# Six of eight experts of a routed layer: token rows fetched by indirect DMA and turned by transposes, in place of a selection by matmul

## The chip, the cores and the metric

The kernel runs on one core of a Trainium2 chip. The metric is the time of one execution on the device in microseconds (us). TensorE (PE in the profile) does the matmuls, ScalarE (ACT) and VectorE (DVE) the elementwise work, GpSimd (POOL) small work and some DMA issues, and SyncE (SP) issues the loads of the weights.

## The reference

Two blocks of two layers each work on 256 tokens of 1024 features in fp32. The change touches one part, the mixture of eight experts at the end of the first block:

```python
probs = softmax(ht @ router)               # 256 tokens, 8 experts
vals, idx = top_k(probs, 2)
gates = (vals / sum(vals)) spread over 8 columns
for e in range(8):                         # w_gate, w_up: 1024 x 2048, w_down: 2048 x 1024
    out += gates[:, e:e+1] * ((silu(ht @ w_gate[e]) * (ht @ w_up[e])) @ w_down[e])
```

Each token has two experts. Where no expert has over 128 tokens, an expert's tokens fit one tile of 128 rows, and the kernel computes only these.

## The kernel before, in words

**Weights.** All weights of the network are one stream of slabs of 1 MB (128 partitions x 2048 fp32). SP loads them into six buffers (`raw`, L561). For each slab ScalarE makes a rounded copy (`whi`, L788) and VectorE the remainder (`wlo = raw - whi`, L1414); both planes have three buffers (`SPLIT = 3`). A product in this precision is three matmuls (L2264 to L2266: whi by the operand's high plane, wlo by its high plane, whi by its low plane). SP may load a slab over an older one when VectorE has made the older one's remainder; ScalarE may write a plane when TensorE has used the slab three before it.

**The experts.** `routed` (one on each engine) walks through the eight experts with `each_expert`: expert 0, a loop of three turns with an odd and an even expert each, and expert 7. An expert's body has the steps k = 2 to 25, one slab each. Step k on ScalarE and VectorE prepares slab k + 2 (`ahead`) and then does the small work of step k, while TensorE multiplies slab k. Of three steps in a row two are "up" slabs (gate and up projection of 256 hidden columns, `up_a` and `up_b`) and one is a "down" slab. So k = 2, 5, 8, 11, 14, 17, 20, 23 are `up_a`, and k = 23 to 25 belong already in part to the next expert: at k = 23 TensorE starts the next expert's first up slab and so needs that expert's whole operand.

**The operand.** Experts go in pairs: while the odd expert of a pair runs, the operands of the next pair are made. VectorE writes the selection matrices (`choose_pair`, L1819: `pick`, 128 x 256 of zeros and ones for each of two token tiles) at k = 3 and 6 (`PICK_AT`). TensorE multiplies the token rows (two planes, `rows_hi` and `rows_lo`) by them (`gather`, L2825, 16 matmuls of 256 columns for four of the eight feature tiles) after the slab's products at k = 8 and again at k = 15 (`GATHER_AT`). ScalarE reads the two experts' tiles out of `acc` over the four steps that follow (`operand`, L902) and VectorE the low plane of the even expert two steps later (`operand`, L1838). The fourth of these frees the `acc` banks for the second gather (`xg_lo_done`), the eighth lets TensorE start the next expert. The odd expert's planes are split later (`ODD_AT`).

Each engine works strictly in its written order; semaphores join the engines. TensorE's wait in `gather` and the wait for `xg_lo_done` at k = 23 stand in front of everything TensorE does later.

**The results** of the experts go to a buffer in memory (`y_rows`) and come back at the end by four indirect DMAs of 128 rows of 4 KB, issued by GpSimd (L698).

Of the kernel before, what the change touches and what calls it, by code (L numbers as in the profile page):

```python
# [27 lines left out]
P = 128  # L28
SEQ = 256
NT = SEQ // P  # L30
D = 1024
# [19 lines left out]
GROUPS = 8  # L51
PER_GROUP = SSM_HEADS // GROUPS
TAPS = 4
GATHER_AT = (8, 15)
PICK_AT = (3, 6)
BACK_AT = (13, 15, 18, 20)
CHOSEN_AT = (5, 8, 10, 11, 13)
ODD_AT = (6, 9, 12, 15)
# [5 lines left out]
def program(nc, a, out):  # L64
    ctx = ExitStack()
    with ctx:
# [312 lines left out]
        yg_hi_done, y_half = sem("yg_hi_done"), sem("y_half")  # L379
        odd_hi_done, odd_lo_done = sem("odd_hi_done"), sem("odd_lo_done")  # L380
        iota_i = area(8832, P).bitcast(I32)
        router_loaded, router_split, router_logits = sem("router_loaded"), sem("router_split"), sem("router_logits")
        router_shift, router_exp, router_done = sem("router_shift"), sem("router_exp"), sem("router_done")
        rank_ready, router_copied, router_tokens = sem("rank_ready"), sem("router_copied"), sem("router_tokens")
# [225 lines left out]
        def _(pool):  # L610
# [70 lines left out]
            for f in stages_used:  # L681
                if f.kind == "router":
                    for e in range(EXPERTS):
                        pool.memset(rank8[:, :, e:e + 1], float(EXPERTS - e)).then_inc(rank_ready, 1)
                    pool.memset(r_ones, 1.0)
                    pool.memset(r_tri, 1.0)
                    pool.iota(iota_i, pattern=[[1, P]], base=0, channel_multiplier=0)
                    pool.drain()
                    pool.tensor_copy(iota, iota_i)
                    pool.affine_select(out=r_tri, in_=r_tri, compare_op=ALU.is_ge, fill=0.0, base=0, pattern=[[1, P]],  # L690
                                       channel_multiplier=-1)
                    pool.drain().then_inc(route_const, 1)
                if f.kind == "ffn" and f.gates is not None:
                    pool.wait_ge(back_ready, 1)
                    pool.wait_ge(y_stored, 16 * EXPERTS)
                    for t in range(NT):
                        for n in range(2):
                            pool.indirect_dma_start(y_back[t][n], None, y_rows[:, :],  # L698
                                                    bass.IndirectOffsetOnAxis(ap=back_row[:, 2 * t + n:2 * t + n + 1], axis=0),
                                                    bounds_check=(EXPERTS - 1) * P - 1, oob_is_err=False).then_inc(y_gathered, 16)  # L700
# [705 lines left out]
        def _(dve):  # L1406
# [424 lines left out]
            def routed(f):  # L1831
                C = f.C
                v, g0 = V_FFN, KT

                def operand(q, kt, base=2):
                    if kt % 2 == 0:
                        dve.wait_ge(xg_hi_done, 4 * q + kt // 2 + 1)
                    r = dve.scalar_tensor_tensor(xg_lo[0][:, kt * P:(kt + 1) * P], acc[in_pair(kt, 0, base)], col(v, g0 + kt),  # L1838
                                                 xg_hi[0][:, kt * P:(kt + 1) * P].bitcast(F32), ALU.mult, ALU.subtract)
                    if kt % 4 == 3:  # L1840
                        r.then_inc(xg_lo_done, 1)

                def odd_operand(q, n):

                    cs = slice(2 * P * n, 2 * P * (n + 1))
                    dve.wait_ge(odd_hi_done, 4 * q + n + 1)
                    r = dve.tensor_tensor(xg_lo[1][:, cs], xg_odd[:, cs], xg_hi[1][:, cs].bitcast(F32), ALU.subtract)
                    if n == 3:
                        r.then_inc(odd_lo_done, 1)

                def last_result_lo(n):

                    cs = slice(512 * n, 512 * n + 512)
                    dve.wait_ge(yg_hi_done, EXPERTS + n)
                    dve.tensor_tensor(yg_lo[:, cs], acc[:, n], yg_hi[:, cs].bitcast(F32), ALU.subtract).then_inc(yg_lo_done, 1)

                def add_back(t, half):

                    cs = slice(512 * half, 512 * half + 512)
                    dve.wait_ge(y_gathered, 16 * 2 * NT)  # L1860
                    for n in range(2):
                        dve.drain()
                        r = dve.scalar_tensor_tensor(x[:, t, cs], y_back[t][n][:, cs], back_gate[:, t, n:n + 1], x[:, t, cs],
                                                     ALU.mult, ALU.add)
                    r.then_inc(x_ready, (EXPERTS - 1) * NT // 4 + (t + half == 0) * 2)

                def at(k, ex, first, last, pair):
                    kind, c = ffn_kind(f, k, ex)
                    if last and k == 3 * C - 3:
                        half_ahead(f.s0, k, C // 2 * ex, 0)  # L1870
                    elif not (last and k >= 3 * C - 2):
                        ahead(f.s0, k, 0, C // 2 * ex)
                    if first and k in CHOSEN_AT:
                        rows_chosen(CHOSEN_AT.index(k))
                    if kind == "up_b":
                        dve.wait_ge(gu_silu, 2 * (f.c0 + c + 1) + 2 * C * ex)
                        dve.tensor_tensor(h_tok[:, 0, :], gu[:, c % 2, FC:2 * FC], silu_g[:, 0, :], ALU.mult).then_inc(gu_read, 2)
                    if last and k in BACK_AT:
                        add_back(BACK_AT.index(k) // 2, BACK_AT.index(k) % 2)
                    if last and k == 3 * C - 3:  # L1880
                        half_ahead(f.s0, k, C // 2 * ex, 1)
                    t = 0 if first and k == 2 else c + 1 if kind == "down" and k != 3 * C - 1 else None
                    if t is not None:
                        dve.wait_ge(tp_hi, f.h0 + t + 1 + C * ex)
                        hi, lo = hT_spare if last and t == C - 1 else hT
                        dve.tensor_tensor(lo[:, 0:2 * P], tp[:, (f.u0 + t) % 2, 0:2 * P], hi[:, 0:2 * P].bitcast(F32),
                                          ALU.subtract).then_inc(tp_read, 1)
                    if last and k == 3 * C - 2:
                        ahead(f.s0, k, 0, C // 2 * ex)
                    odd, q = pair  # L1890
                    if odd and not last:
                        if k in PICK_AT:
                            choose_pair(q + 1, (PICK_AT.index(k),))
                        for n in range(2):
                            if GATHER_AT[n] + 2 < k <= GATHER_AT[n] + 6:
                                operand(q + 1, 4 * n + k - GATHER_AT[n] - 3)
                    if not odd and k - 1 in ODD_AT:
                        odd_operand(q, ODD_AT.index(k - 1))

                for kt in range(KT):  # L1900
                    operand(0, kt, (2, 0)[kt // 4])
                each_expert(dve, at)
                last_result_lo(0)
                last_result_lo(1)
                for n in range(2):
                    dve.wait_ge(scattered, n + 1)
                    add_half(n, lambda t: acc[:, (2, 0)[n] + t], lambda t: gates[:, t, EXPERTS - 1:])
# [291 lines left out]
            for f in stages_used[1:]:  # L2199
# [49 lines left out]
                            add_half(n // 2, lambda t: acc[:, 2 * (n // 2) + t])  # L2249
                elif f.kind == "ffn" and f.gates is not None:  # L2250
                    one_tile_or_all(dve, lambda: (routed(f), opening(f, True)),
                                    lambda: (rows_all(), ffn(f, rest=True), dve.wait_ge(y_gathered, 16 * 2 * NT), opening(f, False)))
                elif f.kind == "ffn":
                    ffn(f, rest=f.opened)

# [2 lines left out]
        def _(pe):  # L2258
# [508 lines left out]
            def router(f):  # L2767
# [38 lines left out]
                first_chunk(g, 1, 1, (2, 3))  # L2806
                idle_products(acc[:, 3], 5)
                pe.wait_ge(rows_lo_done, 2)
                gather(0, 0)
                pe.wait_ge(route_flag, 1)  # L2810
                gather(0, 1, 0)

            def gather(q, n, base=2):

                if n == 0:
                    pe.wait_ge(picked, q + 1)
                    if not isinstance(q, int):
                        pe.wait_ge(xg_lo_done, 2 * q)
                elif base == 2:
                    pe.wait_ge(xg_lo_done, 2 * q + 1)  # L2820
                for kt in range(4 * n, 4 * n + 4):
                    o = acc[:, base + (kt % 4) // 2, 2 * (kt % 2) * P:2 * (kt % 2 + 1) * P]
                    for t in range(NT):
# [10 lines left out]
            def routed(f):  # L2834
# [29 lines left out]
                def at(k, ex, first, last, pair):  # L2864
# [34 lines left out]
                    else:  # L2899
# [4 lines left out]
                        for kt in range(4):  # L2904
                            ks = slice((k0 + kt) * P, (k0 + kt + 1) * P)
                            r = three(gu[:, c % 2], xg_hi[parity][:, ks], xg_lo[parity][:, ks], w[0][:, kt], w[1][:, kt],
                                      kind == "up_a" and kt == 0, kind == "up_b" and kt == 3)
                        r.then_inc(slab_used, 1)
                    if odd and not last and k in GATHER_AT:
                        gather(q + 1, GATHER_AT.index(k))  # L2910

                hidden_gathered()
                each_expert(pe, at)
# [308 lines left out]
```

## Time and profile before

| what | us |
|---|---|
| median of three executions (2036.79 to 2040.88) | 2039.11 |
| the profiled execution, its time | 2038.9 |
| the profiled execution, its span on the core | 2037.2 |
| TensorE busy in the span | 2008.5 |
| VectorE busy | 1440.1 |
| ScalarE busy | 1260.0 |
| GpSimd busy | 105.5 |

The span goes from the first to the last instruction of the core; 1.7 us of the execution's time lie outside it. A busy TensorE means that matmuls follow each other without a gap; their ends overlap, so that the distance between two starts (0.23 us for 512 columns) is the cost of one and not the 0.39 us that a row gives as its duration. In the timeline views a row gives start, duration, engine, line, operation and count, and in brackets the idle time in front of it with what ended that.

### The profile page before, as it was taken

The page shows a single profiled execution, that of the slowest core. Times are in us where ns is not written, and L with a number is a line of the kernel's source. Part 1 is how long each engine was busy: PE and PEld are TensorE (multiplying, and loading weights), DVE is VectorE, ACT ScalarE, POOL GpSimd, SP SyncE. Part 2 cuts the span into 40 slices and gives each one's busy share as a digit, 9 for nine tenths or more (in the row PEclk, how much of TensorE's full clock was granted, in tenths as well). Part 3 has the DMA queues.
Part 4 walks back from the last instruction along what each step waited for, and adds up shares of the span by engine and source line. Part 5 has one row for each costly group of instructions (what it writes and reads, how often), then busy time and mean ns, then how long its engine had stood idle before and what let it go on. Part 6 is the DMA issues. An engine that isn't in the chain of part 4 may idle for free.

```text
span 2037.2 us, 27045 instructions
## 1 busy us (share of the span) xinstructions
PE 2008.5 (99%) x9937; PEld 1688.5 (83%) x9937; DVE 1440.1 (71%) x1587; ACT 1260.0 (62%) x1444; POOL 105.5 (5%) x161
## 2 busy tenths in 40 slices
PE   9999999999999999999999999999999999999999
PEld 9988887778888888887888877888888899888887
DVE  6655557688898898999655685555655579796554
ACT  4454458677777777776544565544555476875553
POOL 2010001000000000010100010000000020130000
PEclk9999999999999999999999999999999999999999
DMA  8556543379999999999665543665666457445661
GB/s 304 184 201 207 196 155 143 125 305 382 348 376 377 367 378 352 382 377 384 211 212 160 212 165 139 213 209 175 228 216 214 158 177 245 166 159 189 214 216 52
DMA packets 129518, 482.37 MB, mean 237 GB/s; under 512 B 69024, under 2 KB 69424, under 8 KB 74768
## 3 DMA queue, kind: packets, MB, share of 16 engines
q1 hardware_dynamic: 124864, 470.45, 63.7%
q10 hardware_dynamic: 3536, 8.10, 1.2%
q0 software_dynamic: 1024, 2.56, 0.5%
q8 instruction: 60, 0.98, 0.2%
q14 instruction: 34, 0.28, 0.0%
HBM read 461.11 MB, written 4.75 MB: 229 GB/s over the span
## 4 chain that ended last, share of the span: by engine, by line
PE 90%; DVE 5%; ACT 2%; issue 1%; DVEq 1%; DMA 0%; ACTq 0%; SPq 0%
PE gu L2264 15%; PE gu L2266 15%; PE gu L2265 15%; PE acc L2264 10%; PE acc L2266 10%; PE acc L2265 10%; PE acc L2360 2%; PE acc L2362 2%; PE acc L2361 2%; DVE wlo L1414 2%; ACT whi L788 1%; PE tp L2293 1%; PE acc L2825 1%; PE tp L2857 1%; PE gu L2439 0%
## 5 line engine op out<-in xcount | busy, mean ns | idle before, releaser
L1414 DVE TENSOR_TENSOR wlo<-raw,whi 128x2048 fp32r<-128x2048 f32 (+2 forms) x422 | 956.6, 2271 | 357.8 <-ACT whi L788 357.0
L788 ACT ACTIVATE whi<-raw 128x2048 fp32r<-128x2048 f32 (+1 forms) x436 | 826.6, 1897 | 138.5 <-PE acc L2266 89.8
L2264 PE MATMUL gu<-whi,actA_hi 128*128 128x512 f32 x1408 | 555.2, 394 | 0.9 <-DVE wlo L1414 0.6
L2266 PE MATMUL gu<-whi,actA_lo 128*128 128x512 f32 x1408 | 548.9, 390 | 0.0
L2265 PE MATMUL gu<-wlo,actA_hi 128*128 128x512 f32 x1408 | 548.5, 390 | 0.0
L2264 PEld LDWEIGHTS gu<-whi,actA_hi 128*128 128x128 f32 x1408 | 265.0, 188 | 56.0 <-issue 2.3
L2266 PEld LDWEIGHTS gu<-whi,actA_lo 128*128 128x128 f32 x1408 | 264.8, 188 | 55.0
L2265 PEld LDWEIGHTS gu<-wlo,actA_hi 128*128 128x128 f32 x1408 | 265.2, 188 | 52.0
L2264 PE MATMUL acc<-whi,hT_hi 128*128 128x512 f32 x656 | 256.6, 391 | 0.5 <-DVE wlo L1414 0.5
L2266 PE MATMUL acc<-whi,hT_lo 128*128 128x512 f32 x656 | 256.0, 390 | 0.0
L2265 PE MATMUL acc<-wlo,hT_hi 128*128 128x512 f32 x656 | 255.7, 390 | 0.0
L2264 PEld LDWEIGHTS acc<-whi,hT_hi 128*128 128x128 f32 x656 | 123.2, 188 | 27.7 <-DVE wlo L1414 1.3
L2266 PEld LDWEIGHTS acc<-whi,hT_lo 128*128 128x128 f32 x656 | 123.2, 188 | 25.8
L2265 PEld LDWEIGHTS acc<-wlo,hT_hi 128*128 128x128 f32 x656 | 123.3, 188 | 24.8
L852 ACT ACTIVATE hT_hi<-big 128x512 fp32r<-128x512 f32 x50 | 31.6, 632 | 151.1 <-DVE big L1489 151.1
L2264 PE MATMUL acc<-whi,actA_hi 128*128 128x512 f32 (+1 forms) x240 | 98.2, 409 | 0.1
L867 ACT ACTIVATE silu_g<-gu,n_rstd 128x256 f32<-128x256 f32 x55 | 26.1, 475 | 114.3 <-PE gu L2266 114.3
L1507 DVE SCALAR_TENSOR_TENSOR h_tok<-gu,n_rstd,silu_g 128x256 f32<-128x256 f32 x110 | 52.4, 480 | 62.0 <-ACT silu_g L867 61.8
L2266 PE MATMUL acc<-whi,actA_lo 128*128 128x512 f32 (+1 forms) x240 | 91.9, 383 | 0.0
L2265 PE MATMUL acc<-wlo,actA_hi 128*128 128x512 f32 (+1 forms) x240 | 91.6, 381 | 0.0
L2360 PE MATMUL acc<-actB_hi,whi 128*128 128x256 f32 x256 | 72.8, 284 | 0.0
L2361 PE MATMUL acc<-actB_lo,whi 128*128 128x256 f32 x256 | 72.6, 284 | 0.0
(452 smaller groups left out, 2354.2 us busy)
## 6 DMA issues: line engine op xcount, KB each, us to landing
raw<-in_slabs SPq DMA_DIRECT2D x427, 1024.0 KB, 5.0
y_rows<-big ACTq DMA_DIRECT2D x7, 512.0 KB, 6.3
raw<-in_slabs SPq DMA_DIRECT2D x4, 576.0 KB, 3.7
hT_hi<-cum_rows ACTq DMA_DIRECT2D x8, 256.0 KB, 3.6
hT_lo<-cum_rows ACTq DMA_DIRECT2D x8, 256.0 KB, 4.3
raw<-in_slabs SPq DMA_DIRECT2D x2, 768.0 KB, 7.3
raw<-in_slabs SPq DMA_DIRECT2D x2, 640.0 KB, 5.3
x<-in_x SPq DMA_DIRECT2D x2, 512.0 KB, 4.5
```

Source lines behind the costliest of these rows:

```text
L788: act.activation(whi[:, n0 % SPLIT, 0:w], raw[:, n0 % RAW, 0:w], ACT.Copy).then_inc(slab_hi, 1)
L852: act.activation(hT[0], hT_all[:, :], ACT.Copy).then_inc(hidden_hi, 1)
L867: act.activation(silu_g[:, 1, :], gu[:, 1, 0:FC], ACT.Silu, scale=n_rstd[:, f.m - 1, 1:2]).then_inc(gu_silu, 1)
L1414: dve.tensor_tensor(wlo[:, n0 % SPLIT, 0:w], raw[:, n0 % RAW, 0:w], whi[:, n0 % SPLIT, 0:w].bitcast(F32), ALU.subtract).then_inc(slab_spli ...
L1507: dve.scalar_tensor_tensor(h_tok[:, t, :], gu[:, t, FC:2 * FC], n_rstd[:, f.m - 1, t:t + 1], silu_g[:, t, :], ALU.mult, ALU.mult).then_inc ...
L2264: pe.matmul(o, xh, wh, start=start, stop=False)
L2265: pe.matmul(o, xh, wl, start=False, stop=False)
L2266: return pe.matmul(o, xl, wh, start=False, stop=stop)
L2293: r = pe.transpose(o, part, ident[:, :])
L2360: pe.matmul(o, w[0][:, kt, bs], aT_hi[:, kt], start=kt == 0, stop=False)
L2361: pe.matmul(o, w[0][:, kt, bs], aT_lo[:, kt], start=False, stop=False)
L2362: r = pe.matmul(o, w[1][:, kt, bs], aT_hi[:, kt], start=False, stop=kt == KT - 1)
```

## The change

The operands of the pairs 1 to 3 (six experts) come another way; pair 0 keeps the selection by matmul.

- GpSimd scales the 256 token rows (two instructions of 128 x 1024) once, after the routing, and stores them to `x_rows` in memory (1 MB).
- In each of the three turns TensorE multiplies `pick` by the tokens' numbers (`index`: four matmuls of two columns, after slab 3). VectorE copies the row numbers to SBUF as integers at k = 5. GpSimd, which waits for that, issues two indirect DMAs of 128 rows of 4 KB, one for each expert of the pair. TensorE turns the rows (`rows_turned`: 8 transposes of 128 x 128 after slab 11 and 8 after slab 17).
- The selection matrices are written at k = 2 and 3. ScalarE's and VectorE's reads of the turned tiles go with `GATHER_AT`, three and two steps later than before: VectorE's reads stand at k = 14 to 17 and 20 to 23 (before: 11 to 14 and 18 to 21).

```diff
-GATHER_AT = (8, 15)
-PICK_AT = (3, 6)
+GATHER_AT = (11, 17)
+PICK_AT = (2, 3)
+INDEX_AT = 3
...
+        xr = [area(4096 + D * n, D) for n in range(2)]
+        x_rows = nc.dram_tensor("x_rows", [SEQ, D], F32, kind="Internal").ap()
...
+                    pool.iota(tok_i[:, :], pattern=[[P, NT]], base=0, channel_multiplier=1)
+                    pool.memset(row_ids[:, :], 0)
                     pool.drain()
                     pool.tensor_copy(iota, iota_i)
+                    for n in range(2):
+                        pool.tensor_copy(tok_r[:, :, n], tok_i[:, :])
...
                 if f.kind == "ffn" and f.gates is not None:
+                    pool.wait_ge(route_flag, 1)
+                    for t in range(NT):
+                        r = pool.tensor_scalar(rows_f[:, t], x[:, t], n_rstd[:, f.m - 1, t:t + 1], None, ALU.mult)
+                    r.then_inc(rows_full, 1)
+                    pool.wait_ge(rows_full, 1)
+                    pool.dma_start(x_rows.rearrange("(t p) d -> p t d", p=P), rows_f).then_inc(rows_stored, 16)
+                    pool.wait_ge(rows_stored, 16)
+                    for q in range(1, EXPERTS // 2):
+                        pool.wait_ge(index_ready, q)
+                        for odd in range(2):
+                            pool.indirect_dma_start(xr[odd], None, x_rows[:, :],
+                                                    bass.IndirectOffsetOnAxis(ap=row_ids[:, odd:odd + 1], axis=0),
+                                                    bounds_check=SEQ - 1, oob_is_err=False).then_inc(rows_in, 16)
+                    pool.wait_ge(rows_in, 16 * (EXPERTS - 2))
                     pool.wait_ge(back_ready, 1)
...
                         if k in PICK_AT:
                             choose_pair(q + 1, (PICK_AT.index(k),))
+                        if k == INDEX_AT + 2:
+                            dve.wait_ge(index_made, q + 1)
+                            dve.tensor_copy(row_ids[:, :], index_at[:, :, 0]).then_inc(index_ready, 1)
...
+            def rows_turned(q, n):
                 if n == 0:
+                    pe.wait_ge(rows_in, 32 * q)
+                else:
                     pe.wait_ge(xg_lo_done, 2 * q + 1)
+                for kt in range(4 * n, 4 * n + 4):
+                    for odd in range(2):
+                        r = pe.transpose(acc[in_pair(kt, odd)], xr[odd][:, kt * P:(kt + 1) * P], ident[:, :])
+                r.then_inc(gathered, 1)
+
+            def index(q):
+                pe.wait_ge(picked, q + 1)
+                pe.wait_ge(xg_lo_done, 2 * q)
+                for odd in range(2):
+                    for t in range(NT):
+                        r = pe.matmul(index_at[:, odd], pick[t][:, odd * P:(odd + 1) * P], tok_r[:, t, :],
+                                      start=t == 0, stop=t == 1)
+                r.then_inc(index_made, 1)
...
                         r.then_inc(slab_used, 1)
+                    if odd and not last and k == INDEX_AT:
+                        index(q + 1)
                     if odd and not last and k in GATHER_AT:
-                        gather(q + 1, GATHER_AT.index(k))
+                        rows_turned(q + 1, GATHER_AT.index(k))
```

## Rows read from the trace of the kernel before

**Rows 1.** The page: busy time of engines, and the chain that ended last.
```profile
PE 2008.5 (99%) x9937; PEld 1688.5 (83%) x9937; DVE 1440.1 (71%) x1587; ACT 1260.0 (62%) x1444; POOL 105.5 (5%) x161
...
PE 90%; DVE 5%; ACT 2%; issue 1%; DVEq 1%; DMA 0%; ACTq 0%; SPq 0%
```

**Rows 2.** Windows: span, busy PE, PEld, DVE, ACT, POOL, granted clock, DMA share, GB/s.
```profile
650.00:670.00 20.00, 20.00 (x99) 16.59 (x98) 17.07 (x15) 15.16 (x17) 0.00 (x0) 1.00 0.92 364
```

**Rows 3.** Waits in the experts (410 to 950): total us, times, longest.
```profile
DVE wlo L1414 <- ACT whi L788: 51.3, 108, 3.0
...
PEld acc L2825 <- DVE actA_lo L1838: 0.6, 3, 0.2
```

**Rows 4.** Timeline, second gather of the second turn: first matmul, next slab's first.
```profile
660.12 0.35 PE L2825 MATMUL acc<-hT_hi,actB_hi 128*128 128x256 f32 x1
...
662.10 0.40 PE L2264 MATMUL acc<-whi,hT_hi 128*128 128x512 f32 x1
```

**Rows 5.** Timeline of TensorE ahead of the experts: transposes, and small matmuls.
```profile
381.95 1.07 PE L2293 MATMUL tp<-ident,x 128*128 128x128 f32 x8 [1.60 <-DVE x L1473]
382.77 0.48 PE L2264 MATMUL acc<-whi,actB_hi 128*128 128x512 f32 x1
...
385.18 0.63 PE L2787 MATMUL acc<-actA_lo,router_hi 128*8 128x256 f32 x4
```

**Rows 6.** Timeline, second turn, end of slab 3 and VectorE's step 3.
```profile
624.39 2.29 DVE L1414 TENSOR_TENSOR wlo<-raw,whi 128x2048 fp32r<-128x2048 f32 x1 [0.42 <-ACT whi L788]
624.45 0.39 PE L2264 MATMUL acc<-whi,hT_hi 128*128 128x512 f32 x1
...
626.93 0.47 DVE L1819 TENSOR_SCALAR hT_hi<-big 128x128 fp32r<-128x128 f32 x2
```

**Rows 7.** Timeline, second turn, end of slab 14 and VectorE's step 14.
```profile
657.40 0.39 PE L2264 MATMUL gu<-whi,actA_hi 128*128 128x512 f32 x1
...
657.48 2.28 DVE L1414 TENSOR_TENSOR wlo<-raw,whi 128x2048 fp32r<-128x2048 f32 x1
...
659.67 0.34 DVE L1838 SCALAR_TENSOR_TENSOR actA_lo<-acc,vecs,actA_hi 128x128 fp32r<-128x128 f32 x1
```

**Rows 8.** Timeline, second turn, slab 23's first matmul and VectorE's step 23.
```profile
682.06 0.47 PE L2264 MATMUL gu<-whi,actA_hi 128*128 128x512 f32 x1
...
684.43 2.29 DVE L1414 TENSOR_TENSOR wlo<-raw,whi 128x2048 fp32r<-128x2048 f32 x1
```

**Rows 9.** The chain that ended last, 400 to 420: start, us, what.
```profile
406.87 2.61 issue
...
411.18 0.43 PE gu L2266
...
416.11 0.23 PE gu L2266
```

**Rows 10.** Windows, the 20 us that follow this gap (columns as in rows 2).
```profile
410.00:430.00 20.00, 20.00 (x87) 16.41 (x86) 14.33 (x14) 13.38 (x13) 0.00 (x0) 0.91 0.59 220
```

**Rows 11.** Timeline of GpSimd: end of the routing's constants, and indirect DMAs.
```profile
393.91 0.29 POOL L690 TENSOR_SCALAR_AFFINE_SELECT big<-big 128x128 f32<-128x128 f32 x1
910.21 1.21 POOL L698 DMA_INDIRECT big<-y_rows,back_row  x1 [516.01 <-DMA y_rows<-big]
911.72 1.81 POOL L698 DMA_INDIRECT big<-y_rows,back_row  x1 [0.30 <-issue]
```

**Rows 12.** Line L698: first moves, and its four indirect DMAs, issue to landing.
```profile
L698 POOLq MOVE  x4: 29/29/29, 909.3 to 911.1; - x4
...
DMA to landing us min/median/max: 9.1/12.2/13.8
```

**Rows 13.** Timeline of TensorE: first matmul that needs those constants; slab 12's first.
```profile
399.07 0.28 PE L2801 MATMUL acc<-big 128*128 128x8 f32 x2
...
648.96 0.39 PE L2264 MATMUL gu<-whi,actA_hi 128*128 128x512 f32 x1
```

**Rows 14.** DMA issues beside the indirect ones (908 to 935): KB, us to landing.
```profile
raw<-in_slabs SPq DMA_DIRECT2D x9, 1024.0 KB, 11.0
```

More of the change, by code:

```diff
@@ L381, in program @@
         iota_i = area(8832, P).bitcast(I32)
+        tok_r = big_r[:, 11280:11280 + 2 * NT].rearrange("p (t n) -> p t n", t=NT)
+        tok_i, row_ids = area(11264, NT).bitcast(I32), area(11268, 2).bitcast(I32)
+        rows_f = area(6144, NT * D).rearrange("p (t n) -> p t n", t=NT)
+        xr = [area(4096 + D * n, D) for n in range(2)]
+        x_rows = nc.dram_tensor("x_rows", [SEQ, D], F32, kind="Internal").ap()
+        index_made, index_ready, rows_full, rows_stored, rows_in = [sem(n) for n in (
+            "index_made", "index_ready", "rows_full", "rows_stored", "rows_in")]
+        index_at = acc[:, 3, 504:508].rearrange("p (e n) -> p e n", e=2)
         router_loaded, router_split, router_logits = sem("router_loaded"), sem("router_split"), sem("router_logits")
@@ L2251, in _ @@
                     one_tile_or_all(dve, lambda: (routed(f), opening(f, True)),
-                                    lambda: (rows_all(), ffn(f, rest=True), dve.wait_ge(y_gathered, 16 * 2 * NT), opening(f, False)))
+                                    lambda: (rows_all(), dve.sem_inc(index_ready, EXPERTS // 2 - 1), ffn(f, rest=True), dve.wait_ge(y_gathered, 16 * 2 * NT), opening(f, False)))
                 elif f.kind == "ffn":
@@ L2808, in router, with gather @@
                 pe.wait_ge(rows_lo_done, 2)
-                gather(0, 0)
+                gather(0)
                 pe.wait_ge(route_flag, 1)
-                gather(0, 1, 0)
-            def gather(q, n, base=2):
+                gather(1, 0)
+            def rows_turned(q, n):
                 if n == 0:
[L2816 to L2819, printed above, removed]
+                    pe.wait_ge(rows_in, 32 * q)
+                else:
                     pe.wait_ge(xg_lo_done, 2 * q + 1)
+                for kt in range(4 * n, 4 * n + 4):
[10 more added lines that the diff above has]
+                r.then_inc(index_made, 1)
+            def gather(n, base=2):
+                if n == 0:
+                    pe.wait_ge(picked, 1)
                 for kt in range(4 * n, 4 * n + 4):
```

## Prediction

> **What bounds the kernel now.** I read the page first: TensorE is busy for 99% of the span and carries 90% of the chain that ended last [rows 1]. So time is gained where TensorE has less to do and lost where it stands still. Then the windows of the experts: in a stretch with a gather TensorE is busy for 20.00 of 20.00 us at full clock, while the DMA engines are at 0.92 [rows 2]. Then the waits of the experts: VectorE waits for ScalarE 108 times, ScalarE is held by TensorE's buffers, and TensorE waits almost for nobody; the only wait that touches this change is the second gather's, 0.6 us in three turns [rows 3]. The reader should see from this that TensorE has no slack: a microsecond for which it is made to wait is not paid back by the weight stream, because the stream already waits for TensorE's buffers. Last the timelines of one turn, to see where VectorE stands when TensorE comes to the places at which the new code waits. All three turns run the same loop body, so I cost one turn and multiply by three.
>
> **Work taken from and given to TensorE.** A gather lasts from 660.12 to 662.10, 1.98 us for 16 matmuls [rows 4]; two of them are 3.96 us a turn. In their place come 16 transposes of 128 x 128: eight of them took from 381.95 to the next matmul at 382.77, 0.82 us [rows 5], so 1.64 us. The four index matmuls have two columns; the nearest row has four matmuls of 256 columns in 0.63 us, the last one's tail of 0.28 included [rows 5], so 0.12 us apart and 0.5 us in all, with zero as the lower bound. Balance: 3.96 - 1.64 - 0.5 = 1.8 us gained in a turn, 5.5 in three. That is all the change can bring.
>
> **First new wait: the index after slab 3.** TensorE finishes slab 3 and could start slab 4 at 624.45 [rows 6]. It now has to wait for the second half of the selection, which VectorE writes in its step 3. Step 3 begins with the remainder of slab 5 (624.39, 2.29 us), then comes the hidden product, then the two comparisons at 626.93 for 0.47 us, which in this trace are the first half but stand at the very same place [rows 6]. They end at 627.40. The other half moves into step 2 and pushes step 3 by less than 0.1, since the remainder waited 0.42 for ScalarE there. TensorE stands still from 624.45 to about 627.5: 3.05 us. Queued behind it are slab 4 and all later slabs. VectorE can't be earlier: the remainder follows ScalarE's copy, and that waits until TensorE has used slab 2.
>
> **Second new wait: the turned rows after slab 17.** The banks of `acc` are free for the second half when VectorE has read the fourth tile. Before, this read stood in step 14 and the gather after slab 15, one slab later; it ended at 659.67 + 0.34 = 660.01 and TensorE came at 660.12, just met [rows 4, 7]. Now the read stands in step 17 and TensorE waits after slab 17, the same slab. Steps 14 and 17 are of one kind (the first up slab behind a down slab). TensorE would be done with slab 14 at 657.40 [rows 7], so the wait is 660.12 - 657.40 = 2.7 us. With VectorE quite undisturbed it would be shorter by the 0.1 between the remainder's start at 657.48 and ScalarE's copy, no more.
>
> **Third new wait: the next expert at slab 23.** TensorE needs the whole operand ahead of slab 23. VectorE's last read moves from step 21 to step 23, behind the remainder of slab 25. That remainder stands at 684.43 for 2.29 us [rows 8], behind ScalarE's copy of the slab, and the copy could not start until TensorE had used slab 22. So the read, 0.34 us long [rows 7], runs from 686.72 to 687.06 and TensorE, ready at 682.06 [rows 8], starts at about 687.15: 5.1 us. This wait is no matter of luck: the chain copy, remainder, read starts when TensorE stops.
>
> Sum of a turn: 3.05 + 2.7 + 5.1 - 1.8 = 9.1 us; three turns 27.2 us.
>
> **The clock.** In this trace one idle gap of TensorE of 2.61 us [rows 9] was followed by a stretch in which the same matmul cost 0.43 us where it costs 0.23 later [rows 9], and the granted clock of those 20 us is 0.91 [rows 10]: the clock fell from 2.4 to 1.2 GHz for a while, and 20 x 0.09 = 1.8 us were lost. The gap of 1.60 us ahead of the transposes [rows 5] had no such stretch. All three new waits are longer than 2.61 us. The bounds are 0 and 1.8 us for each. I charge 1.8 for the long one and two thirds, 1.2, for the two that are near the one example: 4.2 us a turn, 12.6 us in three.
> The Trainium skill ("TensorE: Matmul & The Clock Gate", Part 4: PE-mode transpose) says that transposes do not count as busy for the clock. Here the eight transposes follow directly on the second wait, so by the page the clock would see 2.7 + 0.8 = 3.5 us without work and would fall there too. The rows show 1.60 us idle and 0.82 us of transposes behind it with no fall [rows 5], which is too short to decide it. By the page nine falls would cost 16.2 us where I charge 12.6.
>
> **The rows' way through memory.** In the new kernel slab 4 starts at about 628.0 (the wait and the index) in place of 624.45, so slab 5 at 630.9. From there ScalarE's copy of the turned hidden tile and of slab 7, VectorE's remainder and the copy of the row numbers take some 0.4 + 1.9 + 2.3 + 0.2 us; GpSimd has them at about 635.8. The two nearest indirect DMAs went out at 910.21 and 911.72 [rows 11] and landed 9.1 to 13.8 us after their issues [rows 12]. With the median for the second, it is down 13.7 us after the first issue; with 0.9 us for the wake, from the first move at 909.3 [rows 12] to the issue at 910.21, the rows are there at 650.4. TensorE asks for them after slab 11: slab 12 starts at 648.96 before [rows 13], less the first gather (2.0), plus the delay (3.5): 650.5. So they come just in time. I take 0; with the maximum of rows 12 they are 1.6 us late, and were each DMA to take half as long again, 6 us. The weights do not suffer: beside four such DMAs a slab landed in 11.0 us [rows 14] and the six buffers cover more: a buffer is loaded again when VectorE leaves it and wanted six slabs of some 2.8 us later, less the 4.2 us of ScalarE's and VectorE's own passes, which is 12.6 us. Here there are two such DMAs, not four.
>
> **What costs nothing.** GpSimd's two scalings and the store of 1 MB run after the routing, about 100 us ahead of the first indirect DMA, with the DMA engines at 0.59 then [rows 10]; GpSimd has nothing queued behind them but the new waits. Its five new small instructions end some 1.2 us after 394.2 (each like the 0.29 of rows 11, at most), and TensorE needs the constants at 399.07 [rows 13]. VectorE's copy of two columns is 0.2 us at a step with little else. SP's queue is passed by nothing.
>
> **Sum.** 27.2 + 12.6 = 39.8 us on the profiled execution's 2038.9 us (span 2037.2 and 1.7 around it) gives 2078.7; the median shown is 0.2 above that execution, so I say 2079.
>
> **Rivals.**
> - *The clock stays up.* The gaps are then only gaps: 2038.9 + 27.2 = 2066. For it: one example is thin. Against it: that example is shorter than every one of the new waits. Chance 0.15.
> - *The clock falls after every wait*, by the transposes or without them: 2038.9 + 27.2 + 16.2 = 2082. Chance 0.13, on its own beside the forecast's mixture.
> - *The rows come late* at slab 11, since they are level with TensorE by the rows. 2 us late in each turn gives 6 us, 6 us late gives 18 and a fall of the clock more: 2085 to 2102. Chance 0.16.
> - *VectorE is ahead* (the other side). Were the selection and both reads done before TensorE asks, only the 5.5 us of saved work remained: 2033.5. That takes VectorE 2.7 us earlier at slabs 3 and 17 and 5.1 at slab 23. With three buffers of planes it can't be, because each of these reads stands behind a remainder whose copy begins only when TensorE has left the slab three before. The balance turns at waits of 1.8 us a turn in all. Chance 0.05.
> - *Part of the waits is hidden*, or the slab behind a wait runs quicker for it: 2045 to 2062. Chance 0.07.
> - *The weights pace the experts after all*: then neither the gain nor the waits count, and the time stays. TensorE's 20.00 of 20.00 us speaks against it. Chance 0.02.
>
> **How the numbers follow.** The forecast (three waits a turn, the clock falling after most of them, 2070 to 2082) has 0.42. With the falling and the standing clock, 2066 to 2082, it is 0.70. From there I go to 2060 below, for part of the hidden waits, and to 2094 above, for most of the late rows; some 0.17 is left out. A change of 0.2% (4 us) is about what a measurement of this kernel can tell from none. Faster by more: 0.05; within it: 0.02; slower: 0.93.
>
> **What the profile would show.** TensorE idle in front of the index matmuls (3 us, ended by VectorE's L1819 group), in front of the ninth transpose of each turn (2.7 us, ended by VectorE's read) and in front of the first product of the next expert (5 us, the same), three times each; granted clock below 1.00 in the windows behind them; no idle time or little in front of the first transpose, ended by the DMA if any. Wrong would be: no wait at slab 23 (VectorE's order read wrongly), a clock at 1.00 throughout, or long waits for the rows.

## The result and the profile after

| | before | after |
|---|---|---|
| median, same chip | 2038.86 us (6 runs) | 2086.4 us (6 runs, 2084.85 to 2089.1) |
| span of the profiled execution | 2037.2 us | 2083.1 us |
| mean granted clock | 0.999 | 0.990 |

The changed kernel takes 1.0234 times as long, with an interval of 1.0223 to 1.0244: 47.5 us slower. The prediction said 2079 (2060 to 2094).

The head of the page after, with the span, the busy times and the chain that ended last; to be held against [rows 1]:

```profile
span 2083.1 us, 26999 instructions
...
PE 2021.1 (97%) x9901; PEld 1694.0 (81%) x9901; DVE 1441.5 (69%) x1590; ACT 1259.9 (60%) x1444; POOL 132.1 (6%) x174
...
PE 82%; issue 8%; DVE 4%; ACT 2%; POOL 1%; DVEq 1%; DMA 0%; POOLq 0%; ACTq 0%
```

TensorE has fallen from 99% to 97% of a longer span: it is idle for 62.0 us where it was idle for 28.7, and it is busy for 12.6 us more although it has less to do. The first is time in which it stands still, the second time in which it runs slower. The chain must not be read the same way. Its share of TensorE fell from 90% to 82% because the chain now passes through GpSimd's small work and follows GpSimd back through its own idle time (the 8% "issue", one piece of it 54.60 us from 964.66 on) while TensorE works; e5 below, which is as quick as the kernel before, shows 84% and 7%. The waits of TensorE in the experts (410 to 960) say where it stands still; the columns are the total, the times and the longest, as in [rows 3]:

```profile
PE gu L2294 <- DVE actA_lo L1865: 16.3, 3, 5.5
PE acc L2860 <- DVE hT_lo L1846: 8.5, 3, 2.9
PE acc L2851 <- DVE actA_lo L1865: 7.5, 3, 2.5
```

L2294 is the first product of the next expert, L2860 the index, L2851 a turning transpose. These are the three waits of the prediction, three times each, 16.3 + 8.5 + 7.5 = 32.3 us (forecast 32.6), each released by the instructions it named (the selection, L1846 here, and the read, L1865). The first is best seen in VectorE's timeline, first turn, between TensorE's last work at 547.8 and its next at 553.29:

```profile
547.17 0.34 DVE L1865 SCALAR_TENSOR_TENSOR actA_lo<-acc,vecs,actA_hi 128x128 fp32r<-128x128 f32 x1
547.70 2.29 DVE L1441 TENSOR_TENSOR wlo<-raw,whi 128x2048 fp32r<-128x2048 f32 x1 [0.19 <-ACT whi L815]
549.91 0.42 DVE L1913 TENSOR_TENSOR hT_lo<-tp,hT_hi 128x256 fp32r<-128x256 f32 x1
550.25 0.34 DVE L1865 SCALAR_TENSOR_TENSOR actA_lo<-acc,vecs,actA_hi 128x128 fp32r<-128x128 f32 x1
550.50 2.28 DVE L1441 TENSOR_TENSOR wlo<-raw,whi 128x2048 fp32r<-128x2048 f32 x1
552.70 0.34 DVE L1865 SCALAR_TENSOR_TENSOR actA_lo<-acc,vecs,actA_hi 128x128 fp32r<-128x128 f32 x1
```

Two whole remainders (L1441), from 547.70 on, stand between TensorE and the last read (L1865, 552.70). TensorE's timeline behind that wait, and behind the second:

```profile
531.06 1.97 PE L2851 MATMUL acc<-ident,big 128*128 128x128 f32 x8 [2.52 <-DVE actA_lo L1865]
532.68 0.78 PE L2294 MATMUL gu<-whi,actA_hi 128*128 128x512 f32 x1
533.25 0.63 PE L2295 MATMUL gu<-wlo,actA_hi 128*128 128x512 f32 x1
...
553.29 0.77 PE L2294 MATMUL gu<-whi,actA_hi 128*128 128x512 f32 x1 [5.48 <-DVE actA_lo L1865]
553.85 0.63 PE L2295 MATMUL gu<-wlo,actA_hi 128*128 128x512 f32 x1
...
558.42 0.40 PE L2294 MATMUL gu<-whi,actA_hi 128*128 128x512 f32 x1
558.65 0.39 PE L2295 MATMUL gu<-wlo,actA_hi 128*128 128x512 f32 x1
```

The same product starts every 0.43 us behind the wait (553.85 to 554.28) and every 0.23 us from 558.42 on: TensorE stood at the lower of its two levels for about 5 us. Windows of 20 us behind each of the nine waits, turn by turn (columns as in [rows 2]; the granted clock is the fourth number from the end):

```profile
484.00:504.00 20.00, 17.32 (x80) 14.03 (x79) 15.72 (x15) 12.58 (x11) 5.10 (x2) 1.00 0.88 343
530.00:550.00 20.00, 16.75 (x72) 13.78 (x72) 13.89 (x13) 13.07 (x18) 0.00 (x0) 0.91 0.78 296
553.00:573.00 20.00, 19.71 (x79) 16.05 (x80) 11.16 (x9) 11.49 (x10) 0.00 (x0) 0.87 0.64 236
640.00:660.00 20.00, 19.86 (x77) 16.30 (x78) 12.53 (x10) 10.28 (x8) 5.34 (x2) 0.83 0.71 278
686.00:706.00 20.00, 16.85 (x72) 13.53 (x72) 13.84 (x13) 12.93 (x18) 0.00 (x0) 0.91 0.75 286
709.00:729.00 20.00, 19.87 (x77) 16.09 (x78) 10.68 (x8) 11.20 (x9) 0.00 (x0) 0.84 0.63 223
796.00:816.00 20.00, 19.58 (x83) 16.07 (x84) 13.98 (x12) 10.74 (x10) 5.27 (x2) 0.91 0.79 309
841.00:861.00 20.00, 16.87 (x72) 13.81 (x72) 13.83 (x14) 12.62 (x18) 0.00 (x0) 0.91 0.77 294
863.00:883.00 20.00, 19.16 (x77) 15.61 (x77) 11.15 (x10) 11.20 (x9) 0.00 (x0) 0.85 0.63 238
```

Eight of nine waits were followed by a fall of the clock. Twenty us times what is missing to 1.00, summed over the rows, is 20 x 0.97 = 19.4 us, where 12.6 was charged.

The transfers, in GpSimd's timeline:

```profile
401.77 7.34 POOL L709 TENSOR_SCALAR big<-x,n_rstd 128x1024 f32<-128x1024 f32 x2 [6.21 <-DVEq L2012]
409.42 0.84 POOL L712 DMA_DIRECT2D x_rows<-big  x1 [0.30 <-POOL big L709]
496.76 2.46 POOL L717 DMA_INDIRECT big<-x_rows,big  x1 [86.50 <-DVE big L1923]
499.52 2.63 POOL L717 DMA_INDIRECT big<-x_rows,big  x1 [0.30 <-issue]
```

The scaling was over 87 us ahead of the first row transfer. The six row transfers landed 7.9 to 11.0 us after their issues, and TensorE waited 0.2 us for them in all three turns together.

### The profile page after: what moved, and what is told of

Its sections match the earlier page's. It is cut to its first block, busy times and chain, and to the rows that moved or that the text cites. A ratio compares the mean times of both kernels' runs of the same rounds, so it can differ in the third digit from the quotient of the medians.

```text
span 2083.1 us, 26999 instructions
## 1 busy us (share of the span) xinstructions
PE 2021.1 (97%) x9901; PEld 1694.0 (81%) x9901; DVE 1441.5 (69%) x1590; ACT 1259.9 (60%) x1444; POOL 132.1 (6%) x174
## 4 chain that ended last, share of the span: by engine, by line
PE 82%; issue 8%; DVE 4%; ACT 2%; POOL 1%; DVEq 1%; DMA 0%; POOLq 0%; ACTq 0%
PE gu L2294 15%; PE gu L2296 14%; PE gu L2295 14%; PE acc L2294 9%; PE acc L2296 9%; PE acc L2295 9%; PE acc L2390 2%; PE acc L2392 2%; PE acc L2391 2%; DVE wlo L1441 2%; ACT whi L815 1%; PE tp L2323 1%; PE tp L2904 1%; DMA y_rows<-big 0%; PE tp L3007 0%
## 5 line engine op out<-in xcount | busy, mean ns | idle before, releaser
L1441 DVE TENSOR_TENSOR wlo<-raw,whi 128x2048 fp32r<-128x2048 f32 (+2 forms) x422 | 956.6, 2271 | 385.2 <-ACT whi L815 384.6
L2294 PE MATMUL gu<-whi,actA_hi 128*128 128x512 f32 x1408 | 559.6, 397 | 18.3 <-DVE actA_lo L1865 16.3
L2294 PEld LDWEIGHTS gu<-whi,actA_hi 128*128 128x128 f32 x1408 | 267.4, 190 | 74.7 <-DVE wlo L1441 18.4
L2294 PE MATMUL acc<-whi,hT_hi 128*128 128x512 f32 x656 | 257.9, 393 | 0.5 <-DVE wlo L1441 0.5
L2294 PEld LDWEIGHTS acc<-whi,hT_hi 128*128 128x128 f32 x656 | 124.1, 189 | 27.8 <-DVE wlo L1441 1.3
L2294 PE MATMUL acc<-whi,actA_hi 128*128 128x512 f32 (+1 forms) x240 | 98.1, 409 | 0.1
```

The lines of the kernel that those rows point to most:

```text
L1441: dve.tensor_tensor(wlo[:, n0 % SPLIT, 0:w], raw[:, n0 % RAW, 0:w], whi[:, n0 % SPLIT, 0:w].bitcast(F32), ALU.subtract).then_inc(slab_spli ...
L2294: pe.matmul(o, xh, wh, start=start, stop=False)
```

## The experiments

The theory after the result: 32 us of standing still, close to 17 us of clock behind it, a few us gained by less work. Rivals: the time is lost to the transfers (memory traffic, GpSimd); or the transposes pull the clock down by themselves, not being counted as work.

**The index one slab later** (e1). The row numbers are copied a step after the index instead of two, so the transfers go out as late as before.

```diff
-INDEX_AT = 3
+INDEX_AT = 4
...
-                        if k == INDEX_AT + 2:
+                        if k == INDEX_AT + 1:
```

> The index stands after slab 4 in place of slab 3; the copy of the row numbers stays in step 5. Theory (three waits of TensorE and the clock that falls behind them): the wait of 2.83 us a turn in front of the index goes, 8.5 us in three turns, and with it the two falls of the clock that followed it (6.8 and 3.4 us at half clock, 5.1 us of work): 2086.4 - 13.6 = 2073. The row numbers leave at the same place, so the rows are still level with slab 11. Rival (the wait is only passed on: the rows come late now that TensorE is 2.8 us earlier): a wait for the DMA of up to 2.8 us a turn at slab 11, 2073 to 2086.

Measured: 2071.9 us, 1.0168 (1.0151 to 1.0185). The waits of TensorE in the experts:

```profile
PE gu L2294 <- DVE actA_lo L1865: 16.4, 3, 5.5
PE acc L2851 <- DVE actA_lo L1865: 7.5, 3, 2.5
```

The index's wait is gone and the other two are untouched, so the three are independent. 14.5 us came back for a wait of 8.5; of the rest, 5.2 are the two falls of the clock that stood behind the index (640 to 660 and 796 to 816 above, 3.4 and 1.8). The rival comes true in a small part: TensorE now waits once for the rows, 0.7 us in the first turn.

**The reads one step earlier** (e2).

```diff
-                            if GATHER_AT[n] + 2 < k <= GATHER_AT[n] + 6:
-                                operand(q + 1, 4 * n + k - GATHER_AT[n] - 3)
+                            if GATHER_AT[n] + 1 < k <= GATHER_AT[n] + 5:
+                                operand(q + 1, 4 * n + k - GATHER_AT[n] - 2)
```

> VectorE's reads of the turned tiles stand one step behind ScalarE's, not two: steps 13 to 16 and 19 to 22. Theory: the wait after slab 17 goes (7.5 us in three turns, and 3.4 us at half clock in each, 5.1 us of work); the wait at slab 23 shrinks from 5.45 to about 2.5 us, since the last read then stands behind the remainder of slab 24 and not of slab 25 (8.9 us), and the half clock behind it from 6.8 to 3.4 us or less (5.1 us or more): 2086.4 - 26.6 = 2060. Rival (VectorE then waits for ScalarE's read inside the step, its remainders come late and TensorE waits for a slab in place of the rows): waits of TensorE for VectorE's remainder, 2075 or more.

Measured: 2065.34 us, 1.0135 (1.0118 to 1.0152), 5 above the expectation. The waits of TensorE in the experts:

```profile
PE gu L2294 <- DVE actA_lo L1865: 8.9, 3, 3.0
PE acc L2860 <- DVE hT_lo L1846: 8.5, 3, 2.9
PE acc L2294 <- DVE wlo L1441: 1.7, 1, 1.7
```

One step of VectorE's order takes the 2.5 at slab 17 away and 2.5 of the 5.4 at slab 23. It took 21 us for 14.9 us of waits: again about 6 more. Of the three waits of 3.0 us left at slab 23 only the first was followed by a fall (545 to 565 at 0.91; 690 to 710 and 842 to 862 at 1.00). The rival's sign is there too: a wait of 1.7 for a remainder (last line). It stands behind the three turns, where the kernel before waits 0.5 and e3 2.7; why it varies was not followed up.

**The waits filled with products that nobody uses** (e3). The waits stay as long; TensorE multiplies zeros into banks that are overwritten behind them.

```diff
             def index(q):
...
-                pe.wait_ge(picked, q + 1)
                 pe.wait_ge(xg_lo_done, 2 * q)
+                idle_products(acc[:, 3], 11)
+                pe.wait_ge(picked, q + 1)
...
+                            pe.wait_ge(gu_read, 2 * (f.c0 + c - 1) + 2 * C * ex)
+                            idle_products(gu[:, c % 2], 22)
...
+                    if odd and not last and k == GATHER_AT[1]:
+                        pe.wait_ge(gu_read, 2 * (f.c0 + 6) + 2 * C * ex)
+                        idle_products(gu[:, 1], 10)
```

> Before each of the three waits TensorE multiplies zeros into a bank that is free (11, 10 and 22 matmuls of 512 columns, 2.5, 2.3 and 5.0 us), so that it is busy where it stood idle; all waits and their places stay. Theory: the idle time is filled and costs the same, 32 us in three turns, but the clock stays at 2.4 GHz and the 19 us that I put down to it come back: 2086.4 - 19 = 2067, granted clock 1.00 in all stretches. Rival (the clock is not the rest of the loss, or matmuls of zeros don't hold it): 2082 to 2087.

Measured: 2069.71 us, 1.0151 (1.0134 to 1.0168). Windows around the second and the third wait of the first turn and the index of the second:

```profile
525.00:545.00 20.00, 19.77 (x94) 16.02 (x93) 15.43 (x15) 14.19 (x18) 0.00 (x0) 1.00 0.84 316
545.00:565.00 20.00, 19.53 (x89) 15.70 (x88) 13.88 (x13) 11.82 (x12) 0.00 (x0) 1.00 0.75 283
636.00:656.00 20.00, 19.66 (x91) 15.91 (x90) 15.58 (x14) 12.14 (x10) 5.27 (x2) 1.00 0.89 342
```

The clock stays at 1.00 and the kernel is 16.7 us quicker, though it does more work and comes to its operands no sooner. So it is the idleness that fetched the falls, and 16.7 us are the measured price of the clock; it was mis-sized in the prediction.

**The transfers alone** (e4): the kernel before, with the scaling, the store and six indirect DMAs of fixed rows that nobody reads; gathers as before.

```diff
+                    for t in range(NT):
+                        r = pool.tensor_scalar(rows_f[:, t], x[:, t], n_rstd[:, f.m - 1, t:t + 1], None, ALU.mult)
...
+                        pool.wait_ge(index_ready, q)
+                        for odd in range(2):
+                            pool.indirect_dma_start(xr[odd], None, x_rows[:, :],
...
+                        if k == 5:
+                            dve.sem_inc(index_ready, 1)
```

> The kernel before, with GpSimd's scaling, the store of 1 MB and the six indirect DMAs of 128 rows of 4 KB added at the same places (fixed row numbers), and nobody reads what they bring; the selection by matmul stays. Theory: they run beside the weights, TensorE never waits for them: 2039, within 2 us. Rival (they take DMA time from the weights, or GpSimd's scaling takes VectorE's port): 2.5 MB more at the rate of the experts' stretch, 4.1 MB in all at 0.37 MB a us, so up to 11 us: 2042 to 2050, with waits of TensorE for VectorE's remainder.

Measured: 2040.97 us, 1.0012 (1.0003 to 1.0022): 2.1 us above the kernel before, just within the 2 us around 2039 and not nothing. The rival that the transfers cost the time falls. In the profiled execution 0.7 us is a new wait of TensorE ahead of the first gather and 1.0 a new one behind the experts; both come back in the last section.

**No wait left** (e5): e1, and VectorE's reads at steps 13 to 16 and 19, 20, 21 and 21 (two in the last).

```diff
-                            if GATHER_AT[n] + 2 < k <= GATHER_AT[n] + 6:
-                                operand(q + 1, 4 * n + k - GATHER_AT[n] - 3)
+                            if GATHER_AT[n] + 1 < k <= GATHER_AT[n] + 5 - n:
+                                operand(q + 1, 4 * n + k - GATHER_AT[n] - 2)
+                        if k == GATHER_AT[1] + 4:
+                            operand(q + 1, KT - 1)
```

> The changed kernel with all three waits taken away and nothing else: the index after slab 4, VectorE's reads in steps 13 to 16 and 19, 20, 21, 21 (the last two in one step). Theory: only the work is left, 1.8 us less a turn, 5.5 in three, and against it the 2.3 us that the transfers alone cost: 2038.7 + 2.3 - 5.5 = 2035.5, clock 1.00, and at most 0.7 us of waiting for the rows at slab 11. Rival (the rows come late once TensorE is not held up in front of them; the waits had hidden it): waits for the DMA of 1 to 3 us a turn, 2039 to 2046.

Measured: 2037.75 us, 0.9994 (0.9985 to 1.0003): no difference that can be told from none. All of the change's parts are in, and the 47.5 us are gone: it was the places of the index and the reads, nothing else. Against e4, which has the transfers but not the lighter work, e5 is 3.2 us quicker, 1.1 us a turn where 1.8 was forecast; e6 has the same work and asks what became of the rest.

**All row numbers made in the first expert** (e6): the selections and index matmuls for all three later pairs, and one copy of all row numbers, stand in expert 0, and the two turnings at `GATHER_AT` of the kernel before.

```diff
-GATHER_AT = (11, 17)
-PICK_AT = (2, 3)
-INDEX_AT = 3
+GATHER_AT = (8, 15)
+FIRST_PICK_AT = ((3, 4), (9, 10), (15, 16))
+FIRST_INDEX_AT = (6, 12, 18)
...
-                        pool.wait_ge(index_ready, q)
+                        pool.wait_ge(*((index_ready, 1) if q == 1 else (gathered, 2 * q)))
```

> All selection matrices and row numbers are made while expert 0 runs (12 index matmuls, no wait in front of them), GpSimd fetches a pair's rows as soon as TensorE has turned the pair before, and the turning stands after slabs 8 and 15 with the reads where they were before the change. Theory: the six gathers of 1.98 us become six turnings of 0.82 us, 7.0 us less, the index costs 1.3 us, the transfers 2.3: 2038.7 - 7.0 + 1.3 + 2.3 = 2035.3. Rival (TensorE's work isn't what sets the pace there, or the selection in expert 0 holds it up): 2038 or more.

Measured: 2034.91 us, 0.9980 (0.9971 to 0.9990), the first that beats the kernel before: 4.0 us. In its list of TensorE's waits in the experts the three lines are missing. Against e4 it gains 6.1 us. TensorE's timelines say what the lighter work is worth in a turn; the starts of the first gather or turning of the first two turns, before, in e5 and in e6:

```profile
499.73 0.28 PE L2825 MATMUL acc<-hT_hi,actB_hi 128*128 128x256 f32 x1
638.61 0.28 PE L2825 MATMUL acc<-hT_hi,actB_hi 128*128 128x256 f32 x1
```
```profile
509.52 1.05 PE L2853 MATMUL acc<-ident,big 128*128 128x128 f32 x8
647.44 1.03 PE L2853 MATMUL acc<-ident,big 128*128 128x128 f32 x8
```
```profile
501.91 1.03 PE L2855 MATMUL acc<-ident,big 128*128 128x128 f32 x8
638.68 1.03 PE L2855 MATMUL acc<-ident,big 128*128 128x128 f32 x8
```

A turn takes 138.9 us before, 137.9 in e5 and 136.8 in e6. TensorE's own prices came out as forecast: counted to the next slab's start, the two gathers of the first turn took 1.91 + 1.98, and in the turn of e5 from 627.30 on the index took 0.46 and the turnings 0.79 + 0.85, so 1.8 us less. That e5 keeps only 1.0 of it is due to what lies beside them: two of the waits are not quite gone (665.01 to 665.43 in front of the second turning, where 0.23 is usual, and 680.28 to 680.83 at slab 23, where the kernel before has 0.27), and each of the three places costs about 0.1 of handover. In e6 the index is out of the turn and both waits are gone.

**The scaling later** (e7): e6, with GpSimd's scaling held back until VectorE is done with the first gather.

```diff
-                    pool.wait_ge(route_flag, 1)
+                    pool.wait_ge(xg_lo_done, 2)
```

> As the numbers made in expert 0, but GpSimd starts to scale the rows only when the first pair's operand is finished. Theory: part of what the transfers cost is the wait of 0.7 us ahead of the first gather, where VectorE's comparisons take 1.26 us beside GpSimd's scaling and 0.48 without it; that goes: 0.7 us less than the run with the numbers in expert 0, 2034.6. Rival (GpSimd's scaling then slows VectorE elsewhere, or the rest of the 2.3 us is all of it): no difference or more time.

Measured: 2035.29 us, 0.9982 (0.9973 to 0.9991). The 0.7 us wait at the first gather is gone from the trace, but the time can't be told from that of e6.

**The transposes seven times** (e8): e6, with the eight transposes behind slab 8 written six times more into the same banks, so the output is unchanged.

```diff
-                for kt in range(4 * n, 4 * n + 4):
+                for kt in ([0, 1, 2, 3] * 6 if n == 0 else []) + list(range(4 * n, 4 * n + 4)):
```

> As the numbers made in expert 0, but the eight transposes after slab 8 are done seven times: 48 more in a turn, some 5 us in which TensorE does nothing but transposes. If transposes count as work for the clock: 15 us more than that run, 2050, and a granted clock of 1.00. If they don't, as the Trainium skill says (TensorE: Matmul & The Clock Gate, Part 4: PE-mode transpose): the clock falls in each turn as it did after waits of 5.4 us (6.8 us at half clock), part of it in the transposes themselves, 2058 to 2066.

Measured: 2051.4 us, 1.0062 (1.0047 to 1.0078). TensorE's timeline, first turn, and, from another view, the windows that begin in and behind the 56 transposes of the first two turns:

```profile
500.36 6.27 PE L2855 MATMUL acc<-ident,big 128*128 128x128 f32 x56
```
```profile
500.00:520.00 20.00, 20.00 (x120) 17.41 (x119) 12.54 (x9) 11.76 (x16) 0.00 (x0) 1.00 0.72 281
640.00:660.00 20.00, 20.00 (x120) 17.38 (x119) 12.28 (x10) 11.71 (x15) 0.00 (x0) 1.00 0.66 254
```

Over 6 us of nothing but transposes, longer than the longest wait of the changed kernel, and the granted clock is 1.00. The third turn shows the same. The added 144 transposes cost 16.5 us, 0.11 each, about what the eight of [rows 5] give at full clock; in the changed kernel eight of them took 1.62 us, 0.20 each, where the clock was down (531.06 to 532.68 above). That rival falls too. By the Trainium skill ("TensorE: Matmul & The Clock Gate", Part 4: PE-mode transpose) a transpose does not count as busy in the same way, and the clock should have fallen here. The granted clock of 1.00 disagrees with it, for the fp32 transposes of this kernel.

**Small fills on GpSimd** (e9 to e12). In every kernel with the transfers the norm behind the experts has a slow power on GpSimd, for which ScalarE and then TensorE wait. Does the slow instruction sit at a place in GpSimd's program? Memsets of columns that nobody reads push it on, six and twelve in e6, two and four in the kernel before:

```diff
+                    for n in range(6):
+                        pool.memset(n_half[:, 32 + n:33 + n], -0.5)
```

> e6_numbers_in_expert_0 with six small memsets (of columns that nobody reads) on GpSimd between the expert outputs' gathers and the root of the next norm, in 50 us in which GpSimd waits. In every kernel with the transfers the root's power, on which ScalarE and then TensorE wait, takes 2.51 us and the mask product behind it 0.45; in the kernel before they take 0.72 and 2.10. Theory that the long instruction sits at a place in GpSimd's program: the place falls on another instruction, the power takes 0.7, TensorE's wait of some 1.0 us at the start of the next feed-forward goes, 2034. Rival, that the power is long for what runs beside it then (the transfers' later effects on memory): 2.5 us and the wait stay, 2034.9.

> The same with twelve memsets. Place in the program: the power is long or short by the place alone, so it may differ from that of six memsets. Rival: 2.5 us as before.

> The kernel before, without any of the change, with two such memsets at the same place. Theory of the place: the long instruction, which sits one behind the power in the kernel before, moves ahead by one or two, onto the power or the mean in front of it; the power then takes some 2.5 us and TensorE waits about 1 us more there: 2040. Rival: 0.72 and 2.10 stay, 2038.9.

> The kernel before with four such memsets. Theory of the place: the long instruction moves further ahead, into the memsets, where nobody waits for it; the power takes 0.7. Rival: 0.72 and 2.10 stay on the same two instructions.

Measured: e9 2034.64 us, 0.9981 (0.9972 to 0.9991); e10 2035.62 (one run); e11 2038.2, 0.9998 (0.9989 to 1.0008); e12 2039.72 (one run). GpSimd's timeline in e12, then in e9:

```profile
976.39 0.72 POOL L616 TENSOR_TENSOR n_rstd<-n_ms,n_half 128x2 f32<-128x2 f32 x1 [0.49 <-issue]
977.10 2.10 POOL L747 TENSOR_TENSOR big<-aux 128x128 f32<-128x128 f32 x1
```
```profile
972.45 2.52 POOL L625 TENSOR_TENSOR n_rstd<-n_ms,n_half 128x2 f32<-128x2 f32 x1 [1.07 <-issue]
974.96 0.45 POOL L774 TENSOR_TENSOR big<-aux 128x128 f32<-128x128 f32 x1
```

The power is 0.72 without the transfers and 2.5 with them whatever the number of fills. My theory of a place counted in instructions falls; that something beside GpSimd lengthens it is not shown by this. The cause stays open.

## Why the prediction was right, point by point

The medians, taken one from the next, make the sum of the change: 2.1 for the transfers (e4 less before), -3.2 for the lighter work (e5 less e4), 32.0 for the waits with the clock kept up (e3 less e5), 16.7 for the clock (after less e3). Together they give the measured 47.5, but for rounding; only the split is information, since such differences must add up, and each part is uncertain by about 2 us (the last section says why).

- **The three waits: right, in place, releaser and size.** 8.5 (forecast 9.2), 7.5 (8.1) and 16.3 (15.3). Each stands alone: e1 removes one, e2 removes another and halves the third. They came out of the timeline of before by asking where VectorE stands, in its own order, when TensorE arrives. The chain copy, remainder, read was the right one, as the rows from 547.17 to 552.70 show.
- **The clock: right in kind, mis-sized.** This is the term that failed: 12.6 us were charged, e3 puts it at 16.7, and the windows at 19.4. Some 1.8 of the difference is a fall in the opening, which the kernel before [rows 9, 10] and the profiled execution of e3 have (410 to 430 at 0.91) and that of the changed kernel does not. The prediction took one example's 1.8 us as the upper bound for any wait. The 5.4 us waits were followed by 2.6 to 3.2 us of loss, and one index wait of 2.9 by 3.4, while the first index wait of 2.7 cost nothing. The bound from one row was no bound; the mean over the nine, 2.2, is above it.
- **The lighter work: the prices right, the gain too large as the change stands.** 5.5 forecast, 3.2 in e5, whose turns are 1.0 us shorter. The gathers, transposes and index cost what the rows said; what was left out is their handover to and from the slabs and the short waits that stay. In e6 a turn is 2.1 us shorter.
- **Row transfers and weights: nothing, as said.** TensorE waited 0.2 us for the rows in all; they landed a little sooner (median 9.3) than [rows 12]. The weights did not suffer: no wait on a slab's load was added.
- **What was costed at nothing but was not: the transfers' 2.1 us.** The opening's 0.7 comes from GpSimd's scaling beside VectorE's comparisons (it is gone in e7, where the scaling starts later), 1.0 from the late power; the rest is within the uncertainty. Neither is what the prediction named as cover, "about 100 us ahead of the first indirect DMA": the scaling was hidden from its own consumer and not from VectorE.
- **Inside the range, in part by luck.** 2086.4 lies above the forecast's own 2070 to 2082. The range went up to 2094 for rows that come late, and they did not. The clock (4.1 us too little), the lighter work (2.3 too much) and the transfers (2.1 left out) all erred to the same side; only the waits were 0.6 lower.
- **The rivals.** Clock up throughout: refuted, eight falls in nine waits. Falls after every wait: nearly so; its 2082 was nearer than 2079, but by size, not by the transposes, which e8 acquits. Late rows, waits partly hidden, weights that pace the experts: refuted (0.2 us for the rows, 32.3 us of waits where 32.6 was forecast, no wait added on a load). VectorE ahead: refuted as the change stands, and made nearly true with other places, 2037.75 in e5 and 2034.91 in e6 against that rival's 2033.5.

## What to carry to other kernels

When a step moves on an engine that feeds a saturated TensorE, find where that engine's queue stands at the moment at which TensorE arrives: one slot of its order was here worth 2.5 us each time, and two slots 5.4. Charge such a wait more than its length: here half as much again, for the clock behind it. And judge an idea apart from its places: the same transfers and transposes were 47.5 us slower, level, and 3 to 4 us quicker by where the index and the reads stood.

## What the hardware showed unexpectedly

- **The clock's falls are not a matter of a gap's length alone.** The opening's gap of TensorE was 2.61 us before and the clock fell [rows 9, 10]; after, it was 2.19 and the clock stayed at 1.00; in e3 it was 2.31 and the window 410 to 430 shows 0.91; in e7 it was 2.67, and the window shows 1.00. In e4 and e5 it was 2.16 both times: 1.00 in e4, 0.92 in e5. Gaps of 2.2 to 3.0 us went either way; all of 5.4 us, in the changed kernel and in e1, were followed by a fall.
- **One fall comes and goes between executions.** Of the profiled executions those of before, e3, e5, e6 and e9 show it in the opening (400 to 420 at 0.91), those of e4, e10 and e12 in their first 20 us (0.91), those of e7 and e8 at neither place. 20 x 0.09 is 1.8 us, and the single times of the kernel before scatter by more than that (2036.79 to 2040.88), so a difference of 2 us between medians does not order two kernels. The profiled executions of e6 and before, with one such fall each, are 3.1 us apart (2034.1 and 2037.2), their medians 4.0.
- **GpSimd's scaling slows VectorE.** Two comparisons of VectorE took 1.26 us beside it, as this row of VectorE's timeline after shows, and the next two, later beside the same scaling, 0.47. In e7, where the scaling starts only behind them, both pairs take 0.48. So it was the start of the scaling that slowed them, not all of it. The scaling of one 128x1024 tile took 3.67 us (7.34 for two).

```profile
401.77 1.26 DVE L1846 TENSOR_SCALAR hT_hi<-big 128x128 fp32r<-128x128 f32 x2
402.95 0.47 DVE L1846 TENSOR_SCALAR hT_lo<-big 128x128 fp32r<-128x128 f32 x2
```

- **Some 1.8 us of GpSimd's time change owner.** Without the transfers the long instruction behind the experts is a mask product that nobody waits for (2.10 us), with them it is the power (2.52), and TensorE then waits 1.0 us at the next feed-forward. The fills did not move it.
